# Halving some long expert blocks into two short visits in a mixture-of-experts routing stage

**Trace summary.** The page is one execution under the profiler, slowest core; times in us unless marked ns, Lnnn a source line. Parts: engine busy times, 40 slices in busy tenths (PEclk is TensorE's granted clock), DMA queues, the critical chain, the costliest instruction groups (busy, mean ns, idle before and its releaser), DMA issues. The chain is left out here.

```text
span 2729.5 us, 40005 instructions
## 1 busy us (share of the span) xinstructions
PE 2365.4 (87%) x15530; PEld 1666.3 (61%) x15530; DVE 859.8 (32%) x2117; ACT 435.1 (16%) x1068; POOL 503.5 (18%) x637
## 2 busy tenths in 40 slices
PE   4999869997399999999967997899479999999950
PEld 3999745654366666666637995565366666666630
DVE  1322435555511111001107665466611111110008
ACT  0010123220011111111101113223001111111112
POOL 0000013443011111111110011244111111111117
PEclk8999979998599999999988998899689999999985
DMA  9454430001499999997524102200189999999953
GB/s 346 148 186 156 149 108 16 16 24 47 182 371 385 400 393 383 385 395 301 201 104 144 46 32 81 91 16 24 41 353 386 384 383 395 388 385 380 372 190 132
DMA packets 130953, 608.65 MB, mean 223 GB/s; under 512 B 21056, under 2 KB 24128, under 8 KB 112432
## 3 DMA queue, kind: packets, MB, share of 16 engines
q1 hardware_dynamic: 112400, 569.61, 54.1%
q0 software_dynamic: 17312, 37.79, 3.7%
q10 hardware_dynamic: 1152, 0.03, 0.0%
HBM read 612.77 MB, written 42.83 MB: 240 GB/s over the span
## 5 line engine op out<-in xcount | busy, mean ns | idle before, releaser
L1845 PEld LDWEIGHTS gate_up<-room,w_gate_up 128*128 128x128 f32 x4736 | 536.7, 193 | 32.3 <-issue 32.3
L1845 PE MATMUL gate_up<-room,w_gate_up 128*128 128x128 f32 x4736 | 543.7, 277 | 3.1 <-DVE room L1752 3.1
L1854 PE MATMUL down<-w_down,room 128*128 128x512 f32 x592 | 263.9, 599 | 0.0
L1862 PE MATMUL gate_up_short<-w_gate_up,room 128*64 128x512 f32 x1184 | 262.2, 595 | 0.0
L1761 DVE TENSOR_TENSOR room<-room,gate_up 128x128 f32<-128x128 f32 x148 | 42.6, 288 | 615.7 <-ACT room L1780 615.7
L1862 PEld LDWEIGHTS gate_up_short<-w_gate_up,room 128*64 128x64 f32 x1184 | 81.7, 137 | 176.0 <-issue 176.0
L1854 PEld LDWEIGHTS down<-w_down,room 128*128 128x128 f32 x592 | 109.4, 190 | 126.4 <-issue 123.9
L1764 DVE TENSOR_TENSOR room<-room,gate_up_short 128x256 f32<-128x256 f32 x37 | 15.6, 421 | 508.8 <-ACT room L1786 508.8
L1499 POOL COPY rows_idx<-slot_token 128x1 int32 (+1 forms) x80 | 14.6, 183 | 805.1 <-PE rows_turned L1832 730.5
L1875 PE MATMUL down<-w_down,room 128*64 128x512 f32 x592 | 135.2, 598 | 12.2 <-ACT room L1788 12.2
L1325 PE MATMUL proj<-w_out,mixT 128*128 128x512 f32 x288 | 129.5, 592 | 0.0
(11 more groups left out here) (337 smaller groups left out, 3205.3 us busy)
## 6 DMA issues: line engine op xcount, KB each, us to landing
w_gate_up<-in_w_exp_gate SPq DMA_DIRECT2D x74, 2048.0 KB, 9.2
w_gate_up<-in_w_exp_up SPq DMA_DIRECT2D x74, 2048.0 KB, 13.7
w_down<-in_w_exp_down SPq DMA_DIRECT2D x74, 2048.0 KB
ada_w<-in_w_ada SPq DMA_DIRECT2D x48, 1024.0 KB, 7.0
h_rows<-h SPq DMA_DIRECT2D x18, 512.0 KB, 2.6
w_out<-in_w_out SPq DMA_DIRECT2D x2, 4096.0 KB, 14.1
w_in<-in_w_in SPq DMA_DIRECT2D x2, 3072.0 KB, 17.8
xn<-expert_rows SPq DMA_DIRECT2D x10, 512.0 KB, 4.0
```

Of the source, the lines that this page charges most:

```text
L1845: mm = nc.tensor.matmul(H[j % 2][:, o, :], wgu[0][:, o, k, j * P:(j + 1) * P], xT[0][:, k, :], start=k == 0, stop=k == KT - 1)
L1854: mm = nc.tensor.matmul(Y[:, h, :], hid[:, j, :], wd[0][:, j, h * 512:(h + 1) * 512], start=j == 0, stop=j == JT - 1)
L1862: mm = nc.tensor.matmul(Hs[c * HP:(c + 1) * HP, :, :], xT[1][:, k, :], wgu[1][:, :, k, c * 2 * P:(c + 1) * 2 * P], start=k == 0, stop=k == ...
```

**Timings so far.**

| | us |
|---|---|
| time, median of 3 runs (2728.42 to 2731.85) | 2728.54 |
| the profiled execution's own time | 2731.34 |
| its span | 2729.5 |
| PE (TensorE) busy | 2365.4 (87%) |
| DVE (VectorE) busy | 859.8 (32%) |
| ACT (ScalarE) busy | 435.1 (16%) |
| POOL (GpSimd) busy | 503.5 (18%) |
| PE matmul L1845, gate and up of the long place, x4736 | 543.7 |
| PE matmul L1862, gate and up of the short place, x1184 | 262.2 |
| PE matmul L1854, down of the long place, x592 | 263.9 |
| PE matmul L1875, down of the short place, x592 | 135.2 |

**Computes.**

```python
def grouped_experts(t, expert_idx, gates, w_gate, w_up, w_down):
    ...
    def expert_block(args):
        xblk, e = args
        hid = jax.nn.silu(xblk @ w_gate[e]) * (xblk @ w_up[e])
        return hid @ w_down[e]
    ...

def hier_moe(t, w_router_group, w_router_expert, w_exp_gate, w_exp_up, w_exp_down):
    p_group = jax.nn.softmax((t @ w_router_group).astype(jnp.float32), axis=-1)
    grp = jnp.argmax(p_group, axis=-1).astype(jnp.int32)
    gate_group = jnp.take_along_axis(p_group, grp[:, None], axis=-1)
    logits_e = jnp.einsum('td,dge->tge', t, w_router_expert).astype(jnp.float32)
    logits_sel = jnp.take_along_axis(logits_e, grp[:, None, None], axis=1)[:, 0]
    top_p, top_j = lax.top_k(jax.nn.softmax(logits_sel, axis=-1), TOP_K_FINE)
    top_p = top_p / top_p.sum(-1, keepdims=True)
    expert_idx = grp[:, None] * EXPERTS_PER_GROUP + top_j.astype(jnp.int32)
    return grouped_experts(t, expert_idx, gate_group * top_p, w_exp_gate, w_exp_up, w_exp_down)
```

**Change tried.** The routing counts, beside short and long parts, the experts that have a long part and no short one. From the excess of long over short parts it works out how many experts are to be halved: the excess, if positive, times 171, shifted right by 9 bits, which is a third of it, rounded down. The first so many of those experts give up one long part and get two short parts instead, which stand in the short place in two consecutive turns. The start of each expert's parts, the table and the place of each token are worked out from the new counts. In the place of a token, a row of 64 or more in a short part means the second visit.

```diff
--- before.py
+++ after.py
@@ -1394,13 +1394,15 @@
         both = sb("expert_both", [P, N, NE])
         tot = sb("running_total", [P, N, NE])
         counts = sb("expert_tokens", [P, 2, NE])
-        cmp_n, parts = sb("count_cmp", [P, 2, NE, CB]), sb("expert_parts", [P, 2, NE])
-        ends = [sb(f"part_end{i}", [P, 2, NE]) for i in range(2)]
+        cmp_n, parts = sb("count_cmp", [P, 2, NE, CB]), sb("expert_parts", [P, 3, NE])
+        ends = [sb(f"part_end{i}", [P, 3, NE]) for i in range(2)]
+        whole, moved, ends_n = sb("no_short", [P, NE]), sb("longs_halved", [P, NE]), sb("part_end_new", [P, 2, NE])
+        give, give_i = sb("to_halve", [P, 1]), sb("to_halve_i", [P, 1], I32)
         begin = sb("part_start", [P, 2, NE])
         half, turns, cmp_t = sb("half_parts", [P, 1]), sb("turns", [P, 1]), sb("turn_cmp", [P, TC])
         spare, gap = sb("spare_long", [P, 1]), sb("late_gap", [P, 1])
         late, late_by, lift, limit = sb("late", [P, NE]), sb("late_by", [P, NE]), sb("short_lift", [P, NE]), sb("long_tokens", [P, NE])
-        line, diag, col = sb("lines", [P, 4, NE]), sb("line_diag", [NE, 4, NE]), sb("line_col", [NE, 4])
+        line, diag, col = sb("lines", [P, 5, NE]), sb("line_diag", [NE, 5, NE]), sb("line_col", [NE, 5])
         late_in, early, per_e = sb("late_in", [P, NE]), sb("early", [P, NE]), sb("turn_of_expert", [NE, 2, TC])
         tab_f, tab = sb("table_f", [1, 4 * TC + 1]), sb("table", [1, 4 * TC + 1], I32)
         pre, val, short = sb("rank", [P, N, NE]), sb("place_all", [P, N, NE]), sb("is_short", [P, N, NE])
@@ -1408,7 +1410,7 @@
         rank_i, rank_f = sb("rank_i", [P, 2, N], I32), sb("rank_f", [P, 2, N])
         place_f, place_i = sb("place_f", [P, 2, N]), sb("place_i", [P, 2, N], I32)
         bits_i, bits_f = [sb(f"place_{n}", [P, 2, N], I32) for n in ("turn", "row")], [sb(f"place_{n}_f", [P, 2, N]) for n in ("turn", "row")]
-        bits_s = sb("place_row_short", [P, 2, N])
+        bits_s, second = sb("place_row_short", [P, 2, N]), sb("second_short", [P, 2, N])
         names, digit_i, digit = sb("slot_names", [P, N, 2], I32), sb("slot_digit_i", [P, 2, N, 2], I32), sb("slot_digit", [P, 2, N, 2])
         name_hot = sb("name_hot", [P, N, 2, 2, TC], BF16)
         long_hot, short_hot = sb("long_hot", [P, N, 2, P], BF16), sb("short_hot", [P, N, 2, HP], BF16)
@@ -1601,9 +1603,15 @@
                 for j in range(2):
                     step(sts(cmp_n[:, j, :, :], across(g.k[:, K_IOTA:K_IOTA + CB], NE), float(P), over(counts[:, j, :], CB), ALU.mult, ALU.is_lt))
                 done()
-                step(red(parts[:, :, :], cmp_n[:, :, :, :], AX, ALU.add))
-                done()
-                step(tt(parts[:, 0, :], parts[:, 0, :], parts[:, 1, :], ALU.subtract))
+                step(red(parts[:, 0:2, :], cmp_n[:, :, :, :], AX, ALU.add))
+                done()
+                SHORT, LONG = 0, 1
+                step(nc.vector.memset(begin[:, :, 0:1], 0.0))
+                step(tt(parts[:, SHORT, :], parts[:, SHORT, :], parts[:, LONG, :], ALU.subtract))
+                done()
+                step(ts(whole[:, :], parts[:, SHORT, :], 0.0, None, ALU.is_equal))
+                done()
+                step(sts(parts[:, 2, :], parts[:, LONG, :], 1.0, whole[:, :], ALU.min, ALU.mult))
                 done()
                 src = parts
                 for i in range(5):
@@ -1612,8 +1620,24 @@
                     step(tt(to[:, :, sh:NE], src[:, :, sh:NE], src[:, :, 0:NE - sh], ALU.add))
                     done()
                     src = to
-                SHORT, LONG = 0, 1
-                step(tt(begin[:, :, :], src[:, :, :], parts[:, :, :], ALU.subtract))
+                step(tt(give[:, :], src[:, LONG, NE - 1:NE], src[:, SHORT, NE - 1:NE], ALU.subtract))
+                done()
+                step(ts(give_i[:, :], give[:, :], 0.0, 171.0, ALU.max, ALU.mult))
+                done()
+                step(ts(give_i[:, :], give_i[:, :], 9, None, ALU.arith_shift_right))
+                done()
+                step(nc.vector.tensor_copy(give[:, :], give_i[:, :]))
+                done()
+                step(ts(moved[:, :], src[:, 2, :], give[:, 0:1], None, ALU.min))
+                done()
+                step(tt(ends_n[:, LONG, :], src[:, LONG, :], moved[:, :], ALU.subtract))
+                step(sts(ends_n[:, SHORT, :], moved[:, :], 2.0, src[:, SHORT, :], ALU.mult, ALU.add))
+                done()
+                src = ends_n
+                step(nc.vector.tensor_copy(begin[:, :, 1:NE], src[:, :, 0:NE - 1]))
+                done()
+                step(tt(parts[:, 0:2, :], src[:, :, :], begin[:, :, :], ALU.subtract))
+                done()
                 step(tt(half[:, :], src[:, SHORT, NE - 1:NE], src[:, LONG, NE - 1:NE], ALU.add))
                 step(ts(limit[:, :], parts[:, LONG, :], float(P), None, ALU.mult))
                 step(nc.vector.tensor_copy(line[:, 1, :], src[:, LONG, :]))
@@ -1634,25 +1658,26 @@
                 step(ts(gap[:, :], spare[:, :], 2.0 * P, -float(P), ALU.mult, ALU.add))
                 step(tt(late[:, :], late[:, :], parts[:, SHORT, :], ALU.mult))
                 step(tt(late_in[:, :], late_in[:, :], spare[:, 0:1].to_broadcast([P, NE]), ALU.add))
-                step(ts(line[:, 2, :], begin[:, SHORT, :], 1.0, None, ALU.add))
+                step(nc.vector.tensor_copy(line[:, 2, :], begin[:, SHORT, :]))
                 done()
                 step(tt(late_by[:, :], late[:, :], gap[:, 0:1].to_broadcast([P, NE]), ALU.mult))
                 step(tt(line[:, 3, :], late_in[:, :], late[:, :], ALU.mult))
                 step(tt(early[:, :], parts[:, SHORT, :], late[:, :], ALU.subtract))
                 done()
-                step(tt(line[:, 2, :], line[:, 2, :], early[:, :], ALU.mult))
+                step(tt(line[:, 4, :], line[:, 2, :], early[:, :], ALU.add))
                 step(sts(lift[:, :], begin[:, SHORT, :], 2.0 * P, late_by[:, :], ALU.mult, ALU.add))
                 done()
                 step(sts(lift[:, :], src[:, LONG, :], -2.0 * P, lift[:, :], ALU.mult, ALU.add))
-                step(tt(diag[:, :, :], line[0:NE, :, :], across(g.k[0:NE, K_ID:K_ID + NE], 4), ALU.mult))
+                step(tt(diag[:, :, :], line[0:NE, :, :], across(g.k[0:NE, K_ID:K_ID + NE], 5), ALU.mult))
                 done()
                 step(ts(lift[:, :], lift[:, :], float(P), None, ALU.add))
                 step(red(col[:, :], diag[:, :, :], AX, ALU.add))
                 done()
                 iota0, iota1 = (g.k[0:NE, K_IOTA + j:K_IOTA + j + TC] for j in range(2))
                 step(ts(per_e[:, 0, :], iota0, col[:, 0:1], None, ALU.is_ge))
-                ts(per_e[:, 1, :], iota1, col[:, 2:3], None, ALU.is_equal).then_inc(per_e_ready, 1)
-                done()
+                step(ts(per_e[:, 1, :], iota0, col[:, 2:3], None, ALU.is_ge))
+                done()
+                sts(per_e[:, 1, :], iota0, col[:, 4:5], per_e[:, 1, :], ALU.is_lt, ALU.mult).then_inc(per_e_ready, 1)
                 step(sts(per_e[:, 0, :], iota0, col[:, 1:2], per_e[:, 0, :], ALU.is_lt, ALU.mult))
                 done()
                 sts(per_e[:, 0, :], iota1, col[:, 3:4], per_e[:, 0, :], ALU.is_equal, ALU.add).then_inc(per_e_ready, 1)
@@ -1710,6 +1735,10 @@
                 for i in range(2):
                     step(nc.vector.tensor_copy(bits_f[i][:, :, :], bits_i[i][:, :, :]))
                 step(ts(bits_s[:, :, :], bits_i[1][:, :, :], -float(P), None, ALU.add))
+                step(ts(second[:, :, :], bits_i[1][:, :, :], float(P + HP), None, ALU.is_ge))
+                done()
+                step(tt(bits_f[0][:, :, :], bits_f[0][:, :, :], second[:, :, :], ALU.add))
+                step(sts(bits_s[:, :, :], second[:, :, :], -float(HP), bits_s[:, :, :], ALU.mult, ALU.add))
                 done()
                 wide = lambda x, n: over(x[:, :, :].rearrange("p k t -> p t k"), n)
                 iota = lambda c, n: g.k[:, c:c + n].unsqueeze(1).unsqueeze(1).to_broadcast([P, N, 2, n])
```

**Effect.** The kernel now needs 1.1% less time.

The changed kernel takes 2698.97 us (median of 4 runs, 2697.0 to 2699.82) against 2728.86 us for the kernel before. The ratio is 0.9887, with a 95% interval of 0.987 to 0.9904: 30.8 us less, between 26 and 35. The difference of the two medians is 29.9 us. Both are far above 0.2% of the time, which is 5.5 us.

A forecast was written before the change was run, and what follows sets the result against it. The prediction took each expert-loop turn to be bound by its matmuls, not bytes, so only fewer turns help. From 2728.5 us, minus 35.2 for one turn plus 5.4 for routing gave 2698.7 us, range 2693 to 2706.

The forecast's parts named there:

- A turn is its matmuls, not its bytes: Expert loop: a turn costs its matmuls, 35.2 us in layer 0, at 367 or 193 GB/s; only fewer turns help.
- Layer 0 has 19 long against 15 short parts: Layer 0's expert loop: excess 4, so one long part is halved, 18 turns instead of 19, minus 35.2 us.
- The rival reading: Layer 0's empty loads are partly a repeated expert: excess under three, no turn goes, 2734 us; slower by over 0.2%: 0.04.
- Layer 1 keeps its 18 turns: Layer 1's expert loop: last turn still loads a short expert at 215 GB/s, so no excess and 18 turns stay.
- Weight loads stay the same in number: Expert weight transfers: the change leaves the number of weight loads the same.
- The routing costs 2.7 us a layer: VectorE routing before the first rows' fetch: some eleven dependent steps and four small ones, plus 5.4 us over both layers.
- The sum: Whole kernel: 2728.5 - 35.2 + 5.4 = 2698.7 us.
- The strongest case for the other side: Layer 0's excess is under three, no turn goes, only routing steps are added: 2734 us; slower by over 0.2%: 0.04.

**Why the prediction was right.**

The main cause of the measured outcome is that layer 0 runs 18 turns of its expert loop instead of 19, and that a turn costs 35.18 us whatever stands in it. The run that shows it kept the whole change and put one empty turn, with no tokens and no weights to load, on layer 0: it took 2734.7 us against 2698.97 for the change (36.3 us more by the ratios of the two to the kernel before), and the empty turn's stretch was 35.2 us long at 0 GB/s. The new routing steps, 3.0 us in each layer, take back about 6 us of the turn.

Point by point:

- **A turn is its matmuls, not its bytes.** The prediction took this from stretches of equal length at 367 and at 193 GB/s. Right. The strongest test is that the halved expert's second load, left out by the change, was put back. Its stretch rose from 235 to 388 GB/s and stayed 35.2 us long, with TensorE busy for 34.8 us of it, and the kernel took 2699.5 us.
- **Layer 0 has 19 long against 15 short parts.** This was read from how many stretches at the loop's end carry half the bytes, with the short place's weights landing in their own turn and the long place's one turn ahead. Right: the changed loop has one turn fewer (its last short store begins at 1376.34 instead of 1410.99 us), and its short place is filled up to the last turn but one, as 18 against 17 asks. The rival reading, an excess under three because an expert is repeated in the long place, would have left 19 turns.
- **Layer 1 keeps its 18 turns,** read from weights that still arrive for the short place of its last turn. Right: 36 turns in all. The window that was read for that turn, 2593.4 to 2628.6 us at 215 GB/s, begins 6.5 us too early. The turn's own stretch, 2599.9 to 2635.0 us, carries 135 GB/s, still far from the 11 GB/s of layer 0's last turn, whose short place loads nothing, so the reading stands.
- **Weight loads stay the same in number.** Right: the queue of weight transfers carried 569.61 MB before and after.
- **The routing costs 2.7 us a layer, all of it ahead of the first rows' fetch.** The place was right, the size a little small. It measured 3.0 us in each layer, from 27.4 to 30.5 us and from 24.9 to 27.9. The estimate counted some eleven new dependent steps at 0.23 us, where the diff adds twelve, and left out that the five steps of the prefix sum over the experts' parts and the two that turn its lines for the table also grew, by 0.02 to 0.04 us each, 0.2 us together. With the new steps alone and nothing halved the kernel was 6.8 us slower than before (4.4 to 9.5), where the prediction had 5.4.
- **The sum**, -35.2 + 5.4 = -29.8 us. The medians differ by 29.9. So close an agreement is partly luck. Single executions of one kernel spread over 3 to 13 us, and two terms that the sum lacks nearly cancel: the two routings cost 0.7 us more than was estimated, and in the profiled pair the first turn of layer 1 ended 1.9 us sooner after its routing.

The strongest case for the other side, that no turn would go and only the steps stay, was forecast at 2734 us. The run with nothing halved is just this case, and took 2735.0 us. The two outcomes were as far apart as forecast; what decided between them was the count of the last stretches.

**What to carry to other kernels.**

In a loop whose body runs the same instructions for full and empty places, the price is the number of iterations, and anything done to the work's distribution is worth the whole iterations that it removes: here one of 37, and none when three experts were halved instead of one. Count the iterations before and after with the real data, which the trace gives through the transfers that each iteration makes or skips, and check that the least loaded iteration is as short or as long as the fullest. Set against it what the decision itself costs: twelve dependent steps on tiny tiles, with the older steps that grew, were 3 us each time, so that this scheme needs about a sixth of one turn, over both layers, to pay for itself.

**What the runs showed of the hardware that was not expected.**

**The first rows and the clock's return give and take a few microseconds.** In layer 1 the routing grew by 3.0 us, but the stretch from its start to the last short store only by 1.1. The first turn made up the rest: its short store began 50.0 us after the routing's end in the kernel before and 48.1 us after it in the changed kernel. Two things differ. The first matmuls of the loop, which turn the gathered rows, started 7.0 us after the routing's end in the kernel before (1987.1 us) and 6.4 us after it in the changed kernel (1957.0 us):

```profile
1994.04 1.94 PE L1832 MATMUL rows_turned<-consts,rows 128*128 128x128 f32 x8 [8.87 <-DMA rows<-h_rows,rows_idx]
...
1963.33 1.94 PE L1861 MATMUL rows_turned<-consts,rows 128*128 128x128 f32 x8 [8.27 <-DMA rows<-h_rows,rows_idx]
```

And the granted clock came back sooner. In the kernel before it stood at half speed (1.2 GHz) from the start of layer 1's routing at 1950.1 us to 2000.1 us, in which TensorE was busy for 10 of 50 us. Then (stretch, length, PE busy, clock, DMA share, GB/s):

```profile
1995.10:2000.10 5.00, 3.43 (x17) 0.50 1.00 351
2000.10:2005.10 5.00, 5.00 (x33) 0.69 1.00 424
2005.10:2010.10 5.00, 5.00 (x47) 1.00 0.98 401
```

and in the changed kernel:

```profile
1962.00:1967.00 5.00, 2.10 (x9) 0.50 0.60 167
1967.00:1972.00 5.00, 5.00 (x34) 0.73 1.03 437
1972.00:1977.00 5.00, 5.00 (x48) 1.00 0.97 408
```

Where the mean clock of a stretch is 0.69, the full level (2.4 GHz) has held for 0.38 of its 5 us if it rose once, so it began near 2003.2 us, 9.2 us after the first of these matmuls. In the changed kernel it began near 1969.7 us, 6.4 us after. Work at half speed takes twice the time, so 2.8 us less of it are worth 1.4 us (an estimate from these rows). With the 0.6 us of the rows' earlier start that is 2.0 us, against 1.9 measured.

The kernel with nothing halved has the routing steps of the changed one, but its clock came back near 2009.6 us, 9.3 us after the first matmul, and its first turn ended 49.8 us after the routing, as in the kernel before:

```profile
2001.00:2006.00 5.00, 3.43 (x16) 0.50 0.93 318
2006.00:2011.00 5.00, 5.00 (x31) 0.64 1.01 427
```

So the steps of the routing do not set it. The other three experiments, which all halve in layer 0 and not in layer 1, had it back 6.6 to 6.8 us after the first matmul and ended the first turn of layer 1 47.7 to 47.9 us after the routing. Whether the halving in layer 0 has a part in this, or six single profiles fell so by chance, is not shown. The kernel with the empty turn (early clock in its profile) and the one with nothing halved (late clock) have medians only 0.3 us apart, each over a spread of 7 us. The Trainium skill, "TensorE: Matmul & The Clock Gate", section "What's actually happening", says that the gate has two levels and that the point of transition varies, by 500 ns to either side, with where the first matmul lands. The two levels agree with these traces; the variation here, 6.4 to 9.3 us after the first matmul, is larger than that figure.

**The HBM line of the profile counts what was issued, the queue line what moved.** With the flag at 0 a transfer moves no bytes: putting one load back raised the queue line by 6.29 MB (569.61 to 575.90) and left the HBM line at 599.41 MB. The change itself took 13.4 MB from the HBM line (612.77 before) with not one weight byte less on the queue: that is two weight sets of 6.29 MB that are no longer issued, and 0.8 MB that fits a turn's row fetches (an estimate: 192 rows of 4 KB). The three experiments with 37 turns are back at 612.77 MB, with 569.61 MB on the queue. For bytes, read the queue.
